# Reordering the loads between the pair products and the scan, and the work between the scan and the output passes, in a hybrid decoder layer on one core

## The chip, the cores and the metric

The kernel runs on one NeuronCore of a Trainium2 chip. The metric is the device time of one execution in microseconds (us). Five engines run their own instruction streams and meet through semaphores: TensorE (PE: matmuls and transposes), VectorE (DVE), ScalarE (ACT), GpSimd (POOL), and SyncE (SP), which here only starts DMA transfers. ACT starts DMAs too, on a queue of its own. An engine executes its stream in order: an instruction that waits holds up all that stand behind it.

## The reference

One layer, 1024 prompt tokens and 8 single decode tokens, width 1024, all in f32:

```
u    = rmsnorm(x);  proj = u @ w_in            # split into the parts below
y_a  = (silu(cz) * cb * conv3(cc * ch)) @ w_a_out
xbc  = silu(conv4(sxbc) + bias)                # x: 32 heads x 64, B and C: 4 groups x 128
dt   = softplus(sdt + dt_bias)
y    = chunked SSD scan(x, dt, -exp(a_log), B, C) + d_skip * x    # 8 chunks of 128 tokens
y_s  = (group-wise rmsnorm(y * silu(sz)) * ssm_norm_w) @ w_s_out
k, v = rmsnorm(mem) @ w_mem_kv                 # 256 memory tokens, 4 heads x 256
y_m  = (silu(mz) * softmax(q k^T / 16) v) @ w_m_out
merged = sig(g_a)*y_a + sig(g_s)*y_s + sig(g_m)*y_m
out  = rmsnorm(x + merged @ w_o)
```

The decode tokens pass the same layer with their own conv, state and memory caches. Outputs are also the conv tails, the final states (`p_ssm`, `s_ssm`) and the memory keys and values (`p_mem_k`, `p_mem_v`).

## The kernel before

Columns of a weight matrix are taken 128 at a time (a *tile*). To keep f32 precision on faster matmuls, each operand is split into a rounded high part and a low part (`uhi`, `ulo` for activations, `whi`, `wlo` for weights), and a product is three matmuls for each of eight slices of the inner dimension: `dense` does this for a tile in three *parts* of 344 tokens (`PC`), each into its own bank of `acc`, 24 matmuls a part.

The program goes through these stages, and TensorE is given work in the same order:

1. **Pairs** (`pair_step`, L1803): the conv, z and q columns, with a Strassen-like scheme; POOL splits their weights (`low_slot`, counted by `b_split`; the products are counted by `multiplied`).
2. **dt and memory keys and values**: the dt tile (`dense(pe, dt_tile)`, its weights loaded at L552 and split by POOL in `split_w`, L202 and L204), transposes of the normed memory rows (L1852), then 16 products `kv_product` (L1856), whose weights ACT rounds (`high_w`, L1013) and POOL completes (`low_w`, L831). VectorE turns the dt columns into step sizes and running sums in a long chain (L1417 to L1453); ACT stands at L1046 and L1047 until that chain has reached `dt_ready`.
3. **Scan**: 8 chunks of 4 groups (`ssd_group`, L1890; `act_group`, L1085; `dve_group`, L1566). Each group also makes one weight tile (m_z and gate columns) as filler for TensorE. VectorE makes that tile's low part in `low_main` (L1565), which stands behind `sample_step` (L1488), one 128-row slice of the decode tokens' state update, for which SP loads a slice of `state_ssm` into `sd` (L637) and B and C broadcast into `bcd` (L631).
4. **Output passes** (`out_dense`, `merge`, L1631): four passes over the output weights; in the first two, an attention step is interleaved (`scores` L1949, `softmax` L1652, `exp_scores` L1147, `turn_probs` L1958, `copy_probs` L1155, `values` L1966).

Between 2 and 3, SP's stream is one list (L580 to L641): store the running sums, load the first two groups, load the last memory weights and the first two main tiles, wait for all transposes of keys and values, issue 16 small stores of B and C rows (L605 to L610), store the keys and values (L612), and only then load the first state slice. Between 3 and 4, the list is: activations of the first pass (`first_acts`, L648, the second and third behind waits on the last state step), first output weights, `qx`, query and key slices (L673), gates, then stores of the final state and of the decode tokens' y (L696, which `rows_saved` reports), then `load_att` (L679). VectorE rounds the activations (L1606) and subtracts (`low_part`, L1599). `turn_y` (L1887) transposes the last normed y before the final states are transposed (L1934); ACT scales and stores it (`scale_y`, L1070, L1073, reported by `y_stored`). Then follow the decode tokens' norm on VectorE (L1610 to L1629, with a square root on ACT, L1144), the first softmax, and ACT's wait on `rows_saved` (L1180) ahead of the first `exp_scores`.

The arena is one block of SBUF that the stages reuse by fixed offsets. `first_buf` lies from `FIRST` on, over the keys and values, `bcd` and `sd`.

## Time and profile before

| | |
|---|---|
| median of 3 runs | 2084.57 us (2084.07 to 2085.9) |
| the profiled execution's own time | 2089.17 us |
| its span, first to last instruction | 2087.1 us |
| mean granted clock of TensorE, as a share of full speed | 0.984 |
| busy: TensorE, its weight loads, VectorE, ScalarE, GpSimd | 95%, 91%, 57%, 39%, 42% of the span |

Times in the rows below are from the span's start. A profile row of the timeline gives start, duration, engine, line, operation and operands, the count of instructions merged, and, in brackets, how long the engine had been idle just before and what ended that. The engine names are those above; `SPq` and `ACTq` are DMA issues. The granted clock has two levels here: 1.00 is 2.4 GHz and 0.50 is 1.2 GHz; a value between is a stretch that has both.

### The profile page before, as it was taken

What the parts mean: (1) busy time and instruction counts of PE and PEld (TensorE: products, weight loads), DVE (VectorE), ACT (ScalarE), POOL (GpSimd) and SP (SyncE); (2) the same over time, 40 slices, a digit from 0 to 9 for tenths busy, and PEclk for the clock granted to TensorE, in tenths of its full rate; (3) what the DMA queues carried; (4) which work ended last, traced back from release to release, by engine and by line L of the source; (5) the groups of instructions that cost most, each with busy time, mean ns of one, the idle gap of its engine ahead of it and who ended that gap; (6) DMA issues with size and microseconds to landing.
All of it is one profiled execution on the core that took longest, in us unless ns stands there. A gap on an engine that the chain in (4) does not pass through costs nothing.

```text
span 2087.1 us, 40357 instructions
## 1 busy us (share of the span) xinstructions
PE 1981.3 (95%) x13942; PEld 1898.0 (91%) x13942; DVE 1187.9 (57%) x2076; ACT 813.7 (39%) x1509; POOL 870.7 (42%) x568
## 2 busy tenths in 40 slices
PE   3999999999999999787999999999779999999998
PEld 2999999999999999786999999999769999999986
DVE  6445445544543444454888888888842557564433
ACT  6444444444433333242666666666511202000011
POOL 5788887887877777260000000000122223222800
PEclk9999999999999999898999999999989999999999
DMA  5233332333312211355656676666764796654221
GB/s 140 67 117 101 101 117 85 116 100 106 101 50 81 64 57 57 95 171 165 193 177 213 196 214 190 194 204 194 236 199 129 237 280 191 236 182 153 59 101 72
DMA packets 343730, 299.48 MB, mean 143 GB/s; under 512 B 19751, under 2 KB 306071, under 8 KB 342609
## 3 DMA queue, kind: packets, MB, share of 16 engines
q1 hardware_dynamic: 269266, 201.14, 32.3%
q10 hardware_dynamic: 74410, 97.68, 13.8%
q8 instruction: 27, 0.44, 0.1%
q14 instruction: 27, 0.22, 0.0%
HBM read 222.50 MB, written 76.49 MB: 143 GB/s over the span
## 4 chain that ended last, share of the span: by engine, by line
PE 47%; DVE 3%; DMA 1%; issue 1%; ACT 1%; ACTq 0%; SPq 0%; DVEq 0%
PE acc L211 31%; PE pm L2019 5%; PE pm L1920 3%; PE pm L1921 1%; PE pm L1918 1%; PE pm L1949 1%; PE pm L1966 1%; DVE ulo L1599 1%; PE pm L1887 1%; PE pm L1900 1%; PE pm L1912 1%; DMA arena<-in_state_ssm 0%; ACTq L1137 0%; PE pm L2000 0%; DMA s_y<-arena 0%
## 5 line engine op out<-in xcount | busy, mean ns | idle before, releaser
L211 PE MATMUL acc<-uhi,whi 128*128 128x344 f32 x1560 | 519.7, 333 | 28.0 <-DVE wlo L1565 11.7
L211 PE MATMUL acc<-ulo,whi 128*128 128x344 f32 x1560 | 502.2, 322 | 0.0
L211 PE MATMUL acc<-uhi,wlo 128*128 128x344 f32 x1560 | 502.0, 322 | 0.0
L202 POOL TENSOR_SCALAR whi<-raw 128x1024 fp32r<-128x1024 f32 x33 | 46.3, 1403 | 884.3 <-DMA raw<-in_w_a_out 590.0
L771 POOL TENSOR_TENSOR blo<-wraw,bhi 128x512 fp32r<-128x512 f32 x240 | 344.2, 1438 | 149.3 <-ACT bhi L873 149.3
L211 PEld LDWEIGHTS acc<-uhi,whi 128*128 128x128 f32 x1560 | 297.4, 191 | 40.4 <-issue 26.5
L211 PEld LDWEIGHTS acc<-uhi,wlo 128*128 128x128 f32 x1560 | 296.8, 190 | 5.0 <-issue 4.1
L211 PEld LDWEIGHTS acc<-ulo,whi 128*128 128x128 f32 x1560 | 296.8, 190 | 0.0
L1821 PE MATMUL pm<-slo,bhi 128*128 128x258 f32 x960 | 271.6, 283 | 0.0
L1821 PE MATMUL pm<-shi,bhi 128*128 128x258 f32 x960 | 271.3, 283 | 0.0
L1821 PE MATMUL pm<-shi,blo 128*128 128x258 f32 x960 | 271.1, 282 | 0.0
L873 ACT ACTIVATE bhi<-wraw 128x512 fp32r<-128x512 f32 x240 | 151.0, 631 | 240.2 <-POOL wraw L783 95.1
L1821 PE MATMUL pm<-uhi,bhi 128*128 128x258 f32 x800 | 227.4, 284 | 7.0 <-DVE ulo L1261 7.0
L1821 PE MATMUL pm<-uhi,blo 128*128 128x258 f32 x800 | 226.7, 283 | 0.0
L1821 PE MATMUL pm<-ulo,bhi 128*128 128x258 f32 x800 | 226.5, 283 | 0.0
L1307 DVE TENSOR_TENSOR room<-pm,psb 128x258 f32<-128x258 f32 x112 | 47.6, 427 | 261.4 <-PE pm L1821 238.8
L1821 PEld LDWEIGHTS pm<-shi,bhi 128*128 128x128 f32 x960 | 181.9, 189 | 0.1
L1821 PEld LDWEIGHTS pm<-slo,bhi 128*128 128x128 f32 x960 | 181.8, 189 | 0.0
L1821 PEld LDWEIGHTS pm<-shi,blo 128*128 128x128 f32 x960 | 181.6, 189 | 0.0
L1821 PEld LDWEIGHTS pm<-uhi,bhi 128*128 128x128 f32 x800 | 152.3, 190 | 7.3 <-DVE ulo L1261 7.3
L1821 PEld LDWEIGHTS pm<-uhi,blo 128*128 128x128 f32 x800 | 152.3, 190 | 0.0
L1821 PEld LDWEIGHTS pm<-ulo,bhi 128*128 128x128 f32 x800 | 152.1, 190 | 0.0
(315 smaller groups left out, 4065.5 us busy)
## 6 DMA issues: line engine op xcount, KB each, us to landing
wraw<-in_w_in SPq DMA_DIRECT2D x80, 512.0 KB, 4.7
raw<-in_w_in SPq DMA_DIRECT2D x33, 512.0 KB, 4.2
stage<-s_g SPq DMA_DIRECT2D x32, 516.0 KB, 4.1
arena<-s_cs SPq DMA_DIRECT2D x32, 512.0 KB, 5.8
s_g<-stage ACTq DMA_DIRECT2D x24, 516.0 KB, 2.8
s_xbc<-room ACTq DMA_DIRECT2D x24, 512.0 KB, 2.7
raw<-in_w_mem_kv SPq DMA_DIRECT2D x16, 512.0 KB, 4.0
arena<-s_xbc SPq DMA_DIRECT2D x32, 256.0 KB, 4.2
```

Source lines behind the costliest of these rows:

```text
L202: pool.tensor_scalar(whi[r][:], raw[r][:], 1.0, 0.0, ALU.mult, ALU.add).then_inc(w_high[r], 1)
L211: mm = pe.matmul(out, w[r][:, k, :], a[:, k, c0:c0 + n], start=k == 0 and s == 0, stop=k == KT - 1 and s == 2)
L771: pool.tensor_tensor(slot(blo, j), source_of(b, j), slot(bhi, j).bitcast(F32), ALU.subtract).then_inc(b_split, 1)
L873: act.activation(slot(bhi, j), source_of(b, j), ACT.Copy).then_inc(b_high, 1)
L1307: dve.tensor_tensor(piece(dst, q), bank[SUMS[b][s_of][q]][:, 0:QC], piece(other, q), ALU.add).then_inc(added, 1)
L1599: dve.tensor_tensor(ulo[:, :, cols], acts_buf(b, p) if b < 4 else merged[:, :, cols], uhi[:, :, cols].bitcast(F32), ALU.subtract).then_inc ...
L1821: mm = pe.matmul(bank[to[q]][:, 0:QC], w[:, j * KH + k, :], m, start=first and k == 0 and i == 0, stop=k == KH - 1 and i == 2, skip_group_ ...
L1887: tr = pe.transpose(pm[1][:, k * P:(k + 1) * P], gyn[:, k * P:(k + 1) * P], ident[:])
L1900: tr = pe.transpose(pm[3][:, k * P:(k + 1) * P], xg[b][:, k, :], ident[:])
L1912: tr = pe.transpose(pm[2][:, k * P:(k + 1) * P], zg[b][:, k, :], ident[:])
L1920: pe.matmul(pm[4][:, h * HD:(h + 1) * HD], mm_[:, h, :], xdt[:, h * HD:(h + 1) * HD], start=True, stop=True)
L2019: mm = pe.matmul(pm[2 * q + h][0:n, :], x[:, k, bass.ds(a * P, n)], w[:, half], start=k == 0 and s == 0, stop=k == KT - 1 and s == 2)
```

## The change

Between pairs and scan:

- SP loads the dt tile as soon as the pairs' weights are split, ahead of its wait for the last product but one; the memory rows follow.
- The B and C rows are transposed and copied earlier (a TensorE transpose behind the dt tile, a VectorE copy behind the dt chain). Their 16 small stores move ahead of the first main tile's load; group 0's and group 1's loads move behind the last memory weights, which go first.
- The first state slice is loaded when the last key and value transpose is done, ahead of `bcd` and of the stores of keys and values, which move behind both.

Between scan and output passes:

- `first_buf[1]` moves to the third weight slot, so that only the third part of the activations waits for the last state step. The first output weights and `qx` are loaded ahead of that wait, and the first queries and keys wait for the last z transpose and not for the last y transpose.
- ACT rounds the activations (`high_first`), two parts of them inside the last scan group ahead of `scale_y`; VectorE subtracts between the steps of the last group's norm.
- TensorE transposes the final states first, then does the first scores, then the first output tile part by part, with the last y transpose between its first and second part and the decode tokens' sums between its second and third.
- VectorE does the first softmax and the first merge ahead of the decode tokens' norm; ACT does the first exponentials ahead of that norm's square root, and its wait on `rows_saved` moves behind them. TensorE's first `turn_probs` waits for the end of the decode norm's reads (`qx_copied`).

The diff, cut to its core (moved functions and loop bounds that follow from the above are left out):

```diff
-        first_buf = [view(KT, PC, at=FIRST + p * KT * PC) for p in range(NP)]
+        first_buf = [view(KT, PC, at=FIRST), slot2[:, 0:KT * PC].rearrange("p (k n) -> p k n", n=PC), view(KT, PC, at=FIRST + KT * PC)]
...
+            sp.wait_ge(b_split, NB_STEPS * PAIRS)
+            load_w(sp, dt_tile, w_in[:, :, O_DT:O_DT + P])
             sp.wait_ge(multiplied, 2 * NJ * (PAIRS - 1) + 2 * 6)
             for m in range(NM // P):
                 sp.dma_start(xr[m], I["mem_prompt"][0, m * P:(m + 1) * P, :]).then_inc(rows_in[m], 16)
             sp.dma_start(mwb, I["mem_norm_w"].to_broadcast([P, D])).then_inc(small_in, 16)
-            sp.wait_ge(b_split, NB_STEPS * PAIRS)
...
+            for m in range(NM // P):
+                sp.wait_ge(normed[m], STEPS + 1)
...
+            load_w(sp, kv_tile(4, 0), kv_src(12))
             sp.wait_ge(dd_ready, 2)
             sp.dma_start(s_dd, dd[0:HEADS, :, :]).then_inc(cs_saved, 16)
-            for g in range(2):
-                load_xz(0, g)
-            load_w(sp, kv_tile(4, 0), kv_src(12))
             load_w(sp, kv_tile(4, 1), kv_src(13))
             sp.wait_ge(cs_saved, 80)
-            for g in range(2):
-                load_cs(0, g)
+            load_w(sp, kv_tile(4, 2), kv_src(14))
             for e in range(2):
                 part = slice(e * HD, (e + 1) * HD)
                 sp.dma_start(dec_dd[part, :, :, :], s_dd[e::2].unsqueeze(0).to_broadcast([HD, ZT, 2, NB])).then_inc(dec_in, 16)
-            load_w(sp, kv_tile(4, 2), kv_src(14))
             load_w(sp, kv_tile(5, 0), kv_src(15))
-            for m in range(2):
-                load_w(sp, main_tile(0, m), cols_of(MAIN[m], 0))
-
+            load_cs(0, 0)
+            load_xz(0, 0)
+            sp.wait_ge(par_copied, 7)
+            for c in range(NCH):
+                for s in range(2):
+                    r0 = (s * GROUPS + c // 2) * NB
+                    sp.dma_start(s_bc[c, s], bcr[r0:r0 + NB, :]).then_inc(bc_saved, 16)
+            load_w(sp, main_tile(0, 0), cols_of(MAIN[0], 0))
+            load_cs(0, 1)
+            load_xz(0, 1)
+            load_w(sp, main_tile(0, 1), cols_of(MAIN[1], 0))
             for b in range(3):
                 sp.wait_ge(kv_evac[b], 5 + (b == 1) + OPEN)
             sp.dma_start(s_kt.rearrange("(t p) m -> p t m", p=P), kv_t[:, 0:KT, :]).then_inc(bc_saved, 16)
-            sp.wait_ge(pre_copied, 11)
-            for c in range(NCH):
-                for s in range(2):
-                    r0 = (s * GROUPS + c // 2) * NB
-                    if c % 2 == 0:
-                        sp.dma_start(s_bc[c, s], bcr[r0:r0 + NB, :]).then_inc(bc_saved, 16)
-                        sp.dma_start(s_bc[c + 1, s], bcr[r0:r0 + NB, :]).then_inc(bc_saved, 16)
-            for s, dst in enumerate(("p_mem_k", "p_mem_v")):
-                sp.dma_start(O[dst][0, 0].rearrange("(a m) h d -> m a (h d)", m=P), kv_tok[:, s, :, :]).then_inc(kv_saved, 16)
+            sp.wait_ge(pre_turned, 9)
+            def state_in(k):
+                sp.dma_start(sd, ssm_in[bass.ds(k * P, P)]).then_inc(sd_in, 16)
+            state_in(0)
             sp.wait_ge(bc_saved, 16 * 17)
+            def store_kv():
+                sp.wait_ge(pre_copied, 10)
+                for s, dst in enumerate(("p_mem_k", "p_mem_v")):
+                    sp.dma_start(O[dst][0, 0].rearrange("(a m) h d -> m a (h d)", m=P), kv_tok[:, s, :, :]).then_inc(kv_saved, 16)
...
+                        if first and g == 0:
+                            store_kv()
+                            continue
...
-            first_acts(0)
-            sp.wait_ge(sd_step, 80 + OPEN)
-            first_acts(1)
-            sp.wait_ge(sd_saved, 16 * 16 + OPEN)
+            for p in range(2):
+                first_acts(p)
+            for r in range(2):
+                load_w(sp, out_tile(0, 0, r), out_w(0)[:, :, r * P:(r + 1) * P])
+            sp.dma_start(qx, s_q[:, SEQ:].rearrange("(t p) b -> p t b", p=P)).then_inc(S["qx_in"], 16)
+            sp.wait_ge(sd_step, 79 + OPEN)
             first_acts(2)
...
-            for r in range(2):
-                load_w(sp, out_tile(0, 0, r), out_w(0)[:, :, r * P:(r + 1) * P])
-            sp.dma_start(qx, s_q[:, SEQ:].rearrange("(t p) b -> p t b", p=P)).then_inc(S["qx_in"], 16)
-            sp.wait_ge(y_turned, 32 + OPEN)
+            sp.wait_ge(z_turned, 32)
+            sp.wait_ge(h_added, 32)
...
+            def high_first(p):
+                act.wait_ge(act_in[p], 16)
+                last_piece(act, 0, p)
+                act.activation(uhi[:, :, p * PC:(p + 1) * PC], first_buf[p], ACT.Copy).then_inc(S["act_high"], 1)
...
+                if end:
+                    for p in range(2):
+                        high_first(p)
                 if not first:
                     scale_y(c if g else c - 1, (g - 1) % GROUPS)
...
-                act_group(NCH - 1, g, nxt=g < 2)
+                act_group(NCH - 1, g, nxt=g < 2, end=g == GROUPS - 1)
             square_y(NCH * GROUPS - 1)
+            def copy_h(n):
+                act.wait_ge(S["h_final"], n + 1)
+                act.activation(pso[:, 4 * n:4 * n + 4, :], pm[(3, 4, 2, 3)[n]][:, :].rearrange("p (a b) -> p a b", b=P), ACT.Copy).then_inc(S["h_copied"], 1)
+            for n in range(3):
+                copy_h(n)
             norm_y(NCH * GROUPS - 1)
-            scale_y(NCH - 1, GROUPS - 1)
+            copy_h(3)
+            high_first(2)
+            scale_y(NCH - 1, GROUPS - 1, 4)
 
...
-            act.wait_ge(gy_ready, 32 + OPEN)
-            for n in range(4):
-                act.wait_ge(S["h_final"], n + 1)
-                act.activation(pso[:, 4 * n:4 * n + 4, :], pm[n + (n > 1)][:, :].rearrange("p (a b) -> p a b", b=P), ACT.Copy).then_inc(S["h_copied"], 1)
-            act.wait_ge(S["dec_step"], 3)
-            act.activation(dec_rs, dec_ms, ACT.Sqrt).then_inc(S["dec_root"], 1)
             act.wait_ge(y_stored, 16 * 32 + OPEN)
             load_acts(1)
...
+            exp_scores(0, 0)
+            act.wait_ge(S["dec_step"], 3)
+            act.activation(dec_rs, dec_ms, ACT.Sqrt).then_inc(S["dec_root"], 1)
             act.wait_ge(S["rows_saved"], 16)
-            with act.Fori(0, 3) as i:
+            copy_probs(0, 0)
+            save_att(0, 0)
+            with act.Fori(1, 3) as i:
...
+            dve.wait_ge(par_turned, 3)
+            dve.tensor_copy(bcr[0:64, :], pm[1][0:64, 0:P]).then_inc(par_copied, 1)
...
-            for g in range(GROUPS):
-                dve_group(NCH - 1, g, g == GROUPS - 1)
+            for g in range(GROUPS - 1):
+                dve_group(NCH - 1, g)
+            operands(NCH - 1, GROUPS - 1)
+            skip_part(NCH - 1, GROUPS - 1)
+            sample_output(NCH - 1, GROUPS - 2)
+            outputs(NCH - 1, GROUPS - 1)
+            low_part(0, 0)
+            inverse_root(NCH - 1, GROUPS - 1)
+            low_part(0, 1)
...
+            low_part(0, 2)
...
+            softmax(0, 0)
+            merge(0, 0, 0)
             dve.wait_ge(S["dec_summed"], 1)
...
-            for p in range(NP):
-
-                dve.wait_ge(act_in[p], 16)
-                last_piece(dve, 0, p)
-                cols = slice(p * PC, (p + 1) * PC)
-                dve.tensor_copy(uhi[:, :, cols], first_buf[p]).then_inc(S["act_high"], 1)
-                low_part(0, p)
...
+            merge(0, 0, 1)
+            gate_att(0, 0)
+            dve.wait_ge(S["h_saved"], 16)
+            with dve.Fori(1, 3) as i:
                 softmax(i, 0)
...
+            pe.wait_ge(tip_step, 9)
+            pe.transpose(pm[1][0:64, 0:P], bcx.rearrange("p t b -> p (t b)"), ident[:]).then_inc(par_turned, 1)
...
-            turn_y(NCH - 1, GROUPS - 1)
-
-            pe.wait_ge(h_added, 33)
-            pe.wait_ge(gyn_ready, 32 + OPEN)
-            pe.wait_ge(y_out, 128 + OPEN)
-            for n in range(4):
-                for k in range(4):
-                    tr = pe.transpose(pm[n + (n > 1)][:, k * P:(k + 1) * P], hT[:, n, k * P:(k + 1) * P], ident[:])
-                tr.then_inc(S["h_final"], 1)
-            pe.wait_ge(S["dec_sq_done"], 1)
-            pe.matmul(pm[2][:, 0:P], ones[:], dec_sq.rearrange("p t b -> p (t b)"), start=True, stop=True).then_inc(S["dec_summed"], 1)
-            pe.wait_ge(S["qx_in"], 16)
-            pe.transpose(pm[2][0:64, P:2 * P], qx.rearrange("p t b -> p (t b)"), ident[:]).then_inc(S["qx_turned"], 1)
-            pe.wait_ge(S["h_copied"], 2)
-            def out_dense(b, i, r):
+            def out_dense(b, i, r, parts=range(NP)):
+                dense(pe, out_tile(b, i, r), acts=(S["act_split"], b * NP), parts=parts)
...
+            pe.wait_ge(h_added, 33)
+            pe.wait_ge(gy_ready, 32 + OPEN)
+            for n in range(4):
+                if n == 3:
+                    pe.wait_ge(S["h_copied"], 1)
+                for k in range(4):
+                    tr = pe.transpose(pm[(3, 4, 2, 3)[n]][:, k * P:(k + 1) * P], hT[:, n, k * P:(k + 1) * P], ident[:])
+                tr.then_inc(S["h_final"], 1)
+            pe.wait_ge(y_out, 124 + OPEN)
+            scores(0, 0)
+            out_dense(0, 0, 0, parts=(0,))
+            pe.wait_ge(S["h_copied"], 2)
+            turn_y(NCH - 1, GROUPS - 1, 4)
+            out_dense(0, 0, 0, parts=(1,))
+            pe.wait_ge(S["h_copied"], 3)
+            pe.wait_ge(S["dec_sq_done"], 1)
+            pe.matmul(pm[2][:, 0:P], ones[:], dec_sq.rearrange("p t b -> p (t b)"), start=True, stop=True).then_inc(S["dec_summed"], 1)
+            pe.wait_ge(S["qx_in"], 16)
+            pe.transpose(pm[2][0:64, P:2 * P], qx.rearrange("p t b -> p (t b)"), ident[:]).then_inc(S["qx_turned"], 1)
+            out_dense(0, 0, 0, parts=(2,))
+            pe.wait_ge(S["h_copied"], 4)
+            pe.wait_ge(S["dec_step"], 1)
+            pe.wait_ge(S["qx_copied"], 1)
+            pe.wait_ge(y_out, 128 + OPEN)
+            turn_probs(0, 0)
+            out_dense(0, 0, 1)
+            values(0, 0)
             for half in range(2):
-                with pe.Fori(0, 4) as i:
+                with pe.Fori(1 - half, 4) as i:
                     scores(i, half)
                     out_dense(half, i, 0)
                     turn_probs(i, half)
```

## Rows read from the trace of the kernel before

**Rows 1.** Waits of TensorE: who for whom, us in total, times, longest.

```profile
PE pm L1958 <- DVE arena L1663: 12.7, 1, 12.7
...
PE pm L211 <- POOL wlo L831: 5.8, 3, 2.8
```

**Rows 2.** Timeline of TensorE from the pairs' end to the scan's second group.

```profile
875.74 0.63 PE L211 MATMUL acc<-uhi,whi 128*128 128x344 f32 x1 [11.03 <-POOL wlo L204]
...
886.02 1.91 PE L1852 MATMUL pm<-ident,arena 128*128 128x128 f32 x16
...
920.36 0.38 PE L211 MATMUL pm<-mhi,whi 128*128 128x256 f32 x1 [2.76 <-POOL wlo L831]
...
956.42 0.91 PE L1900 MATMUL pm<-ident,arena 128*128 128x128 f32 x4 [1.74 <-DVE arena L1474]
...
982.22 0.65 PE L211 MATMUL acc<-uhi,whi 128*128 128x344 f32 x1 [11.73 <-DVE wlo L1565]
```

**Rows 3.** Timeline of TensorE from the scan's end on.

```profile
1503.32 1.12 PE L1887 MATMUL pm<-ident,arena 128*128 128x128 f32 x4 [8.03 <-ACT arena L1084]
...
1540.01 1.96 PE L1958 MATMUL pm<-ident,arena 128*128 128x128 f32 x8 [12.67 <-DVE arena L1663]
...
1557.43 3.62 PE L1949 MATMUL pm<-arena 128*128 128x256 f32 x16
```

**Rows 4.** Windows: stretch, its length, busy time of each engine, granted clock, DMA.

```profile
870.00:875.00 5.00, 0.00 (x0) 0.00 (x0) 4.96 (x5) 2.34 (x2) 3.71 (x2) 0.50 0.56 197
```

**Rows 5.** The chain that ended last: one scan group's 48 products, undisturbed.

```profile
1005.83 7.55 PE acc L211 x48
```

**Rows 6.** Timelines of POOL and of ACT, pairs to memory products.

```profile
871.21 1.85 POOL L202 TENSOR_SCALAR whi<-raw 128x1024 fp32r<-128x1024 f32 x1 [23.80 <-DMA raw<-in_w_in]
...
864.75 0.39 ACT L917 ACTIVATE room<-pm 128x258 f32<-128x258 f32 x1 [0.99 <-PE pm L1821]
...
916.17 0.21 ACT L1047 ACTIVATE arena<-arena 32x8 f32<-32x8 f32 x1 [5.84 <-DVE arena L1448]
```

**Rows 7.** Timeline of VectorE, memory rows to the first state step.

```profile
872.08 6.13 DVE L1397 TENSOR_TENSOR hist_s<-hist_s,par 128x192 f32<-128x192 f32 x3
...
887.42 2.48 DVE L1408 TENSOR_TENSOR mlo<-pm,mhi 128x512 fp32r<-128x512 f32 x4 [7.23 <-ACT mhi L1023]
...
977.41 1.23 DVE L1488 TENSOR_TENSOR arena<-arena 128x1024 f32<-128x1024 f32 x1 [15.54 <-DMA arena<-in_state_ssm]
```

**Rows 8.** Timeline of SP's DMA issues, pairs to scan.

```profile
861.86 0.83 SPq L549 DMA_DIRECT2D arena<-in_mem_prompt  x2
...
922.81 2.34 SPq L195 DMA_DIRECT2D raw<-in_w_mem_kv  x2
...
956.40 0.32 SPq L609 DMA_DIRECT2D s_bc<-arena  x1
...
966.81 0.82 SPq L637 DMA_DIRECT2D arena<-in_state_ssm  x1
```

**Rows 9.** Timeline of SP's DMA issues, scan to output passes.

```profile
1473.10 25.46 SPq L648 DMA_DIRECT2D arena<-s_a  x3
...
1526.64 0.39 SPq L696 DMA_DIRECT2D s_y<-arena  x1
...
1543.86 0.37 SPq L673 DMA_DIRECT2D arena<-s_q  x1
```

**Rows 10.** By line, L696 and then L1073: from issue to landing.

```profile
DMA to landing us min/median/max: 8.3/8.3/8.3
...
DMA to landing us min/median/max: 2.4/4.8/7.7
```

**Rows 11.** By line, L1599 and L1131: duration in ns, minimum, median, maximum.

```profile
L1599 DVE TENSOR_TENSOR ulo<-arena,uhi x12: 3024/3036/5101, 1505.2 to 1990.1; 128x2752 fp32r<-128x2752 f32 x12
...
L1131 ACT ACTIVATE uhi<-arena x9: 2487/2509/2521, 1637.9 to 1987.5; 128x2752 fp32r<-128x2752 f32 x9
```

**Rows 12.** Timelines of VectorE and ACT at the first softmax.

```profile
1523.11 0.28 DVE L1610 TENSOR_REDUCE arena<-pm 128x32 f32<-128x128 f32 x1
...
1535.18 1.28 ACT L1153 ACT_TABLE_LOAD   x1 [11.09 <-DMA s_y<-arena]
```

103 lines of the change are left out of this document (48 added, 55 removed).

## The prediction

> **What bounds the kernel now.** I read the page first: TensorE is busy nearly all the span, so what can be won is its idle time and the clock that idle time costs. The waits of TensorE then name who ends that idle time, the timeline of TensorE says where it lies, and the windows and the chain say what it does to the clock. The reader is to see three clusters. At the pairs' end TensorE stands 11.03 us for POOL's split of the dt weights; at the scan's second group 11.73 us for VectorE's low part of a main tile; around the scan's end 8.03 us for the last norm and 12.67 us for the first softmax [rows 2, 3]. Smaller ones lie among the memory products, 5.8 us in three waits [rows 1], and ahead of the first group, 1.74 us [rows 2]. These sum to about 51 us; everywhere else TensorE runs without a break. So the question at each place is which wait ends next when the named one is gone. I keep to the clock of the trace of before and call a shift negative when work comes earlier.
>
> **A, pairs to memory products.** POOL had been idle 23.80 us when it began the dt split at 871.21 [rows 6], so the pairs' weights were all split at 847.4. The load stood behind the memory rows, which SP issued at 861.86 [rows 8], and landed by 871.21, so 9.4 us after those. Issued at 847.4, and as slow as that, it lands by 856.8; the split takes at most the 4.5 us from 871.21 to TensorE's start at 875.74, and is done at 861.3. TensorE's products end at 864.71 (875.74 less 11.03). What is late next is ACT's last read-out, which ends at 865.14 [rows 6]. The 11.03 us become 0.4: -10.6.
>
> The 48 products of the dt tile's first two parts took 10.28 us (875.74 to 886.02 [rows 2]); undisturbed, as many take 7.55 [rows 5]. The granted clock had fallen to 0.50 while TensorE stood [rows 4]; without the gap it doesn't fall, -2.7 more. So the memory transposes can start at 872.7, 13.3 us earlier. The memory rows are in time: VectorE goes on to L1397, behind their norms, at 872.08 [rows 7].
>
> Not all of it is kept. The memory products need VectorE's low parts (L1408), which ended at 889.90, 3.9 us after the transposes began [rows 2, 7]: at the earliest 876.6 now. But ACT reads those transposes only behind the silu of the decode tips, and the tips are L1397, ended at 878.2 [rows 7], and some small adds. If L1397 stays as slow and the adds take 2 us, L1408 ends near 884; POOL's dt split, beside which it ran, is now gone, so I take 879, nearer the early end. The long VectorE chain of the step sizes starts behind L1408 and keeps its length. ACT waits for it at L1047, 5.84 us before [rows 6], and the 2.76 us of TensorE at 920.36 follow from that [rows 2]. They stay, and all behind them shifts with the chain: **A = -10.9, between -6 and -13.3.**
>
> **B, memory products to the scan.** Behind 920.36 are the other 3.0 us of the three waits: TensorE waits for the last memory weights, issued at 922.81 behind the stores of the running sums and six group loads [rows 1, 8]. The new order issues the first of them straight behind those stores, some 2.7 us sooner, enough to end most of it. Against that, 16 small stores at 0.32 us each, 5.1 us of SP's time [rows 8], now stand ahead of the first main tile's load, on which TensorE's next product hangs. Between +2 (they cost all, the waits go) and -4 (they are hidden behind the products, and the clock gains a little), I take -2. The 1.74 us ahead of L1900 are VectorE's copies of keys and values and stay.
>
> The large wait: the state slice was issued at 966.81 and VectorE began with it at 977.41, 10.6 us later [rows 7, 8], behind two stores of a megabyte each. From there, three state instructions and the low part took 4.8 us to TensorE's start at 982.22. Now the slice is issued when the last transpose is done, 1.74 us before 956.42, at 954.7 [rows 2]. With the same 10.6 us it lands at 965.3, and the low part is ready at 970.1. TensorE comes to need it at 970.49 (982.22 less 11.73). All 11.73 go, even with the slow landing; `bcd`, issued next, has a microsecond or two more before it costs anything, and each one beyond costs one. The 24 products behind that gap no longer run at the low clock: half of A's 2.7, -1.4 as an estimate. The stores of keys and values are now hidden behind the first group. **B = -2 - 11.7 - 1.4 = -15.1, between -10 and -18.**
>
> **C, scan to output passes.** TensorE's last scan product ends at 1495.3 (1503.32 less 8.03 [rows 3]). ACT rounds a part in 2.51 us [rows 11]; two of them, 5.0, go into the time in which it waited for the last y, and cost nothing as long as that wait is there. The final states need the last y, for which I give half of the 8.03 us (the other half is the norm): 1499.3. Sixteen transposes and the first scores, 3.6 us for the scores by the steady row [rows 3] and, partly at the low clock, as much for the transposes, then part 0 (half of 7.55) and the y transpose: about 1511.5. ACT scales y and issues its store (an estimate: 1.6 us for four small activations and an issue), and the landing takes 2.4 to 7.7, median 4.8 [rows 10]: 1518. ACT issues the next activations, 1 us, and only then does the exponentials; from their table load to the end of the softmax it is 4.8 us (1535.18 to 1540.01 [rows 3, 12]): 1523.9. TensorE has finished the first output tile at 1519.6 and stands. And it stands on: `turn_probs` now waits for the decode norm, which took 3.5 us from L1610 to the store [rows 9, 12], and stands behind the first merge (three multiplications of 344 columns, for which I give 1.4) and gets a table load (1.28) for its root, because ACT comes from exponentials. That gives 1530.1 where it was 1540.01: -9.9.
>
> Now what follows is late. The decode y is stored at 1530 and not at 1526.64; with 8.3 us [rows 9, 10] it lands at 1538.3. SP then goes through its list, 8.9 us before from that landing (1534.9) to the next queries at 1543.86: issue at 1547.2, landing some 4.8 later by the nearest row, 1552. TensorE comes to the next scores 17.4 us behind `turn_probs` [rows 3], at 1547.5, and would wait 4.5 us: -5.5. Against that, in before the next activations were loaded at the same time as that store and that list; they are now issued near 1519 and out of the way, so store and list should be quicker, and with 4.5 us less the wait is gone. **C = -7.5, between -3 and -10.**
>
> In C also lies the place where a rule speaks against the change. The subtraction of one part takes 3.0 us alone and up to 5.1 beside POOL's splits of the first output weights [rows 11]. Those weights come earlier now, so the splits move off the subtractions and into the last scan group, where POOL did nothing; VectorE loses there what it lost here, some 2 us a split, most of it while TensorE works through its main tile. I count nothing for it. The Trainium skill, "SBUF — State Buffer", section "Who interferes with whom", says that a VectorE instruction with two SBUF inputs and a GpSimd instruction that reads SBUF exclude each other for a whole instruction, and the loser fully blocks. The trace agrees as far as the 5.1 beside the 3.0. By that rule VectorE could lose a whole split at the worst moment, and the sum would be 2055.5 in place of 2051.
>
> **The sum.** -10.9 - 15.1 - 7.5 = -33.5. The profiled execution took 2089.17 us in all, 2.07 around its span, so 2055.7 for such an execution. It lies 4.6 above the median of the runs, 2084.57, and the gaps are no part of that: 2084.57 - 33.5 = **2051**.
>
> **The rivals.**
> 1. *The first softmax gives C back.* If the last y lands as slowly as 7.7 us, and store and list stay at 8.3 and 8.9, C is -3: 2055.6; were the new order no better than the old there, C is 0: 2058.6. For: `turn_probs` hangs on a longer chain than before. Against: in before, all three subtractions and the 8.3 us of the decode y's store lay ahead of the first exponentials [rows 9, 10, 12]; neither does now.
> 2. *POOL holds VectorE in the last scan group.* One split of 4.5 us [rows 6] late at the last y: 2055.5. For: 5.1 beside 3.0. Against: TensorE has 7.55 us of main-tile products there as cover.
> 3. *B's wait moves on.* The 16 stores cost all 5.1 us, and `bcd`, a megabyte, lands some 5 us behind the state slice: B is near -6, 2060. Against: the 12 us by which the slice comes sooner.
> 4. *More than forecast.* L1408 ends at 876.6, the 16 stores are hidden, the next queries are in time: -13.3 - 18 - 10 = -41.3, 2043.
> 5. *Slower.* ACT, in its one stream, now waits in the last scan group for the first two parts of activations, ahead of `scale_y`. That place is reached near 1492, and from about 1495 each microsecond of delay costs one. With 33 us to lose, it decides if the second part lands after some 1530. For: nothing else is ahead of so much work. Against: SP came to the first of them at 1473.10, and only the waits on the state spread the three over 25.46 us [rows 9]. Price 38 us or more: 2089.
> 6. *It does not do what it says:* the waits were on something behind the named instruction, and the same gaps come back: 2084.6. Against: POOL's 23.80 us idle and VectorE's 15.54 [rows 6, 7].
>
> **How the numbers follow.** Forecast (2046 to 2056 about 2051) 0.55; rival 1, 0.13; rival 2, 0.07; rival 3, 0.07; rival 4, 0.12; rival 5, 0.04; rival 6, 0.02. A measurement of this kernel can tell about 0.2%, 4.2 us, from no change. Faster: the first five, 0.94; same 0.02; slower 0.04. The range runs from rival 4's 2043, a microsecond beyond, to the sum of the late bounds, -6 - 10 - 3 = -19, 2065.6, trimmed to 2063: it leaves out rivals 5 and 6 and the tails.
>
> **What would show it.** Right: TensorE starts the dt tile within a microsecond of the pairs' end, at clock 1.00; it waits 0 to 4 us for L1408; no wait of over 2 us between the first and second scan group; a wait near 10 us ahead of the first `turn_probs`, ended by VectorE's copy behind the decode norm and not by the softmax; a wait of 0 to 5 us for the second scores. Wrong: the dt chain longer than before (A), a wait for `whi` of the first main tile above 5 us (B), or a gap between last scan product and first scores above 10 us (C, rivals 2 and 5).

## The result, and the profile after

Median 2055.39 us (2053.88 to 2055.5, 4 runs) against 2084.6 us (2084.07 to 2085.9, 4 runs) for the kernel before on the same chip: a ratio of 0.9857, 95% interval 0.984 to 0.9874, or 29.2 us. The forecast was 2051, range 2042 to 2063. The profiled executions stand further apart: 2089.17 and 2055.33 us, 33.8 us, where the terms summed to 33.5.

The waits of TensorE after (who for whom, us in total, times, longest), the six largest behind the pairs:

```profile
PE pm L1970 <- DVE stage L1683: 8.7, 1, 8.7
PE pm L1986 <- DVE arena L1568: 6.0, 1, 6.0
PE pm L211 <- POOL wlo L839: 3.4, 1, 3.4
PE acc L211 <- DVE wlo L1487: 2.4, 1, 2.4
PE acc L211 <- DVE ulo L1608: 2.2, 1, 2.2
PE pm L1881 <- DVE mlo L1429: 1.7, 1, 1.7
```

The 11.03 at the dt tile and the 11.73 at the second group [rows 2] are gone. The timeline of TensorE after shows where the rest lies; its rows stand in the order of [rows 2, 3], with line numbers of the changed kernel:

```profile
866.52 0.40 PE L211 MATMUL acc<-uhi,whi 128*128 128x344 f32 x1 [0.52 <-issue]
...
874.13 1.91 PE L1876 MATMUL pm<-ident,arena 128*128 128x128 f32 x16
...
911.42 0.38 PE L211 MATMUL pm<-mhi,whi 128*128 128x256 f32 x1 [3.41 <-POOL wlo L839]
...
935.68 0.64 PE L211 MATMUL acc<-uhi,whi 128*128 128x344 f32 x1 [2.36 <-DVE wlo L1487]
...
947.33 0.66 PE L1926 MATMUL pm<-ident,arena 128*128 128x128 f32 x4 [1.74 <-DVE arena L1495]
...
960.42 0.42 PE L211 MATMUL acc<-uhi,whi 128*128 128x344 f32 x1 [0.60 <-DVE wlo L1586]
...
1470.65 1.08 PE L1947 MATMUL pm<-arena 128*128 128x512 f32 x2
...
1477.73 3.87 PE L1986 MATMUL pm<-ident,arena 128*128 128x128 f32 x16 [6.00 <-DVE arena L1568]
1482.07 3.69 PE L1961 MATMUL pm<-arena 128*128 128x256 f32 x16 [0.47 <-issue]
...
1506.51 1.94 PE L1970 MATMUL pm<-ident,arena 128*128 128x128 f32 x8 [8.68 <-DVE stage L1683]
...
1524.98 3.62 PE L1961 MATMUL pm<-arena 128*128 128x256 f32 x16
```

Against [rows 2, 3]: the memory transposes come 11.9 us earlier (874.13, 886.02), the fourth row of memory products 8.9 (911.42, 920.36), the first group's transposes 9.1 (947.33, 956.42), the second group's main tile 21.8 (960.42, 982.22), the scan's last product 23.6 (its end is 1471.73; it was 1495.3), the first `turn_probs` 33.5, the second scores 32.5, and the end of the span 33.9. This execution's pairs ended 1.3 us later than those of before (866.00, 864.71), so A is 1.3 better than these differences say.

The windows, with the columns of [rows 4], confirm the part of A that is clock: 48 products from 866.52 to 874.13, 7.6 us as in [rows 5], at clock 1.00 where [rows 4] had 0.50.

```profile
866.00:874.00 8.00, 7.48 (x48) 7.51 (x49) 6.57 (x7) 6.80 (x10) 1.56 (x1) 1.00 0.73 256
...
1506.50:1512.00 5.50, 5.49 (x22) 5.50 (x23) 0.00 (x0) 1.08 (x2) 0.00 (x0) 0.50 0.45 89
```

The second row is the stretch behind the 8.68 us: TensorE works without a break, at a granted clock of 0.50, which is 1.2 GHz.

VectorE, in the order of time. At 872.62 the three instructions that took 6.13 us beside POOL's dt split [rows 7] take 3.23. At 955.62 the state step waits for B and C (`s_bc`), not for the state slice. In the scan's last group two products over 128x1024 take 3.4 us. Then the softmax division, the decode norm from its first sum, and the copy on which `turn_probs` waits:

```profile
872.62 3.23 DVE L1418 TENSOR_TENSOR hist_s<-hist_s,par 128x192 f32<-128x192 f32 x3
...
879.00 2.48 DVE L1429 TENSOR_TENSOR mlo<-pm,mhi 128x512 fp32r<-128x512 f32 x4 [1.13 <-ACT mhi L1031]
...
955.62 1.22 DVE L1509 TENSOR_TENSOR arena<-arena 128x1024 f32<-128x1024 f32 x1 [2.83 <-DMA arena<-s_bc]
...
1464.32 3.42 DVE L1548 TENSOR_TENSOR arena<-arena 128x1024 f32<-128x1024 f32 x1
...
1469.11 3.38 DVE L1517 TENSOR_TENSOR arena<-arena 128x1024 f32<-128x1024 f32 x1
...
1500.20 1.22 DVE L1659 TENSOR_TENSOR arena<-arena,stage 128x1024 f32<-128x1024 f32 x1
...
1502.61 0.28 DVE L1664 TENSOR_REDUCE arena<-pm 128x32 f32<-128x128 f32 x1
...
1506.03 0.27 DVE L1683 COPY stage<-pm 64x128 f32<-64x128 f32 x1
```

POOL's splits of the first output weights, and by line the usual time of that first product (ns, minimum, median, maximum):

```profile
1463.95 2.72 POOL L204 TENSOR_TENSOR wlo<-raw,whi 128x1024 fp32r<-128x1024 f32 x1
...
1468.73 2.67 POOL L204 TENSOR_TENSOR wlo<-raw,whi 128x1024 fp32r<-128x1024 f32 x1
```

```profile
L1548 DVE TENSOR_TENSOR arena<-arena x32: 1217/1226/3421, 951.0 to 1464.3; 128x1024 f32<-128x1024 f32 x32
```

Each slow product began right behind a start of a split and ended 2.2 us late, about what that split still had to run (2.3). The same product takes 1.23 us at the median of its 32.

SP's issues: the sixteen small stores stand ahead of the first main tile's load; and the decode y's store (1506.13) stands ahead of the next queries (1517.77):

```profile
922.67 5.49 SPq L602 DMA_DIRECT2D s_bc<-arena  x16
928.27 0.41 SPq L195 DMA_DIRECT2D raw<-in_w_in  x1
...
945.63 0.37 SPq L612 DMA_DIRECT2D arena<-in_state_ssm  x1
...
1506.13 0.39 SPq L704 DMA_DIRECT2D s_y<-arena  x1
...
1517.77 0.37 SPq L683 DMA_DIRECT2D arena<-s_q  x1
```

### The profile page after: what moved, and what is told of

It reads as the page before. It is cut to its first block, busy times and chain, and to the rows that moved or that the text cites. A ratio compares the mean times of both kernels' runs of the same rounds, so it can differ in the third digit from the quotient of the medians.

```text
span 2053.2 us, 40326 instructions
## 1 busy us (share of the span) xinstructions
PE 1979.5 (96%) x13942; PEld 1896.3 (92%) x13942; DVE 1178.5 (57%) x2073; ACT 821.5 (40%) x1513; POOL 867.7 (42%) x568
## 4 chain that ended last, share of the span: by engine, by line
PE 88%; DVE 5%; DMA 2%; POOL 1%; issue 1%; ACT 1%; SPq 1%; ACTq 1%; DVEq 0%; POOLq 0%
PE acc L211 32%; PE pm L1845 31%; PE acc L1845 8%; PE pm L2058 5%; PE pm L1946 3%; PE pm L1961 1%; PE pm L1978 1%; PE pm L1947 1%; PE pm L1944 1%; PE pm L1913 1%; PE pm L1926 1%; PE pm L1938 1%; ACTq L1159 1%; POOL slo L813 0%; DVE arena L1462 0%
## 5 line engine op out<-in xcount | busy, mean ns | idle before, releaser
L211 PEld LDWEIGHTS acc<-uhi,whi 128*128 128x128 f32 x1560 | 296.5, 190 | 17.9 <-issue 13.1
```

What stands on the lines that cost most here:

```text
L211: mm = pe.matmul(out, w[r][:, k, :], a[:, k, c0:c0 + n], start=k == 0 and s == 0, stop=k == KT - 1 and s == 2)
```

## Experiments

All times are medians; the kernel before ran beside each on the same chip. Rows with the same time in the column "before" come from one chip; the changed kernel itself ran on the first chip of all (the section on the result) and on the one with 2085.85, so elsewhere an edit is compared with it through the ratio.

| kernel | us | before | ratio, 95% interval |
|---|---|---|---|
| part A alone | 2077.28 | 2086.64 | 0.9952 (0.9935 to 0.9969) |
| part B alone | 2069.8 | 2086.64 | 0.9916 (0.9899 to 0.9932) |
| part C alone | 2078.7 | 2086.64 | 0.9959 (0.9945 to 0.9973) |
| changed kernel, second chip | 2052.3 | 2085.85 | 0.9829 (0.981 to 0.9848) |
| + small stores behind | 2050.45 | 2085.85 | 0.982 (0.9801 to 0.984) |
| + norm between | 2052.68 | 2085.85 | 0.9834 (0.9815 to 0.9852) |
| + exponential later | 2054.26 | 2085.85 | 0.9839 (0.982 to 0.9859) |
| + splits behind the scan | 2050.14 | 2087.69 | 0.9825 (0.981 to 0.9841) |
| + scores first | 2055.46 | 2087.69 | 0.9855 (0.9835 to 0.9875) |
| + stores, norm, scores | 2052.1 | 2087.69 | 0.9828 (0.9812 to 0.9843) |
| + stores, norm, splits | 2045.42 | 2087.74 | 0.9803 (0.9787 to 0.9818) |

### The kernel before, again

> The kernel before, profiled a second time, to see where the 4.6 us lie by which its profiled execution (2089.17) was above the median of its runs (2084.6). Theory (a): they lie in one of the waits that the change removes, so that the sum of the forecast was made against waits that are 4 to 5 us shorter in most executions; then one of the gaps of 11.03, 11.73, 8.03 or 12.67 us is that much shorter here, and the span is near 2082.5. Theory (b), the forecast's: they are spread or outside the gaps; then the four gaps are within 1 us of the first profile.

Its one execution took 2083.99 us. The four gaps were there as in [rows 2, 3]:

```profile
875.90 0.62 PE L211 MATMUL acc<-uhi,whi 128*128 128x344 f32 x1 [10.27 <-POOL wlo L204]
...
981.09 0.66 PE L211 MATMUL acc<-uhi,whi 128*128 128x344 f32 x1 [11.80 <-DVE wlo L1565]
...
1502.10 0.69 PE L1887 MATMUL pm<-ident,arena 128*128 128x128 f32 x2 [8.03 <-ACT arena L1084]
...
1538.79 1.96 PE L1958 MATMUL pm<-ident,arena 128*128 128x128 f32 x8 [12.66 <-DVE arena L1663]
...
1556.16 3.62 PE L1949 MATMUL pm<-arena 128*128 128x256 f32 x16
```

None differs from the first profile by more than 0.8 us, so theory (b) holds for this pair. The second scores came at 1556.16, 1.3 us ahead of [rows 3], but the end of the span 5.2 us ahead: the other 3.9 lie behind the second scores, in TensorE's waits for VectorE during the decode tokens' attention and the last passes. The first profile has 1.28, 0.89, 0.79 and 3.55 us there, this one 2.31 in all.

### Each part alone

Part A is the first hunk of the loads (it also has SP's wait for the normed memory rows, ahead of the small loads):

```diff
+            sp.wait_ge(b_split, NB_STEPS * PAIRS)
+            load_w(sp, dt_tile, w_in[:, :, O_DT:O_DT + P])
             sp.wait_ge(multiplied, 2 * NJ * (PAIRS - 1) + 2 * 6)
```

> The early load of the dt tile alone. Theory (the forecast's A): 10.9 us less than before, between 6 and 13.3, so 2073.7; TensorE starts the dt tile within 1 us of the pairs' end. Rival (the gain of one stage is given back behind it): the step-size chain on VectorE or the waits ahead of the scan take it, less than 5 us.

-9.4 us, near the -10.9 of the forecast. In its trace TensorE starts the dt tile 0.52 us behind the pairs' end; the gap at the second group, which this part leaves alone, is 13.56 us where [rows 2] has 11.73.

Part B is SP's list from the memory weights to `store_kv`, with the earlier transpose and copy of the B and C rows:

```diff
+            load_w(sp, kv_tile(4, 0), kv_src(12))
...
+            sp.wait_ge(pre_turned, 9)
...
+            state_in(0)
...
+                            store_kv()
```

> The order of loads and stores between the memory products and the scan alone. Theory (the forecast's B): 15.1 us less, between 10 and 18, so 2069.5; the state slice lands before TensorE needs the second group's weights. If theory (a) on the 4.6 us holds for this place, about 10.5 us less.

-16.8 us, against -15.1. Its trace has no wait of TensorE of 0.3 us or more between the first and the second group, and one of 3.58 us at the first main tile.

Part C is all between scan and output passes:

```diff
+                if end:
+                    for p in range(2):
+                        high_first(p)
...
+            scores(0, 0)
+            out_dense(0, 0, 0, parts=(0,))
...
+            softmax(0, 0)
+            merge(0, 0, 0)
             dve.wait_ge(S["dec_summed"], 1)
```

> The order from the scan to the output passes alone. Theory (the forecast's C): 7.5 us less, between 3 and 10, so 2077; a wait near 10 us ahead of the first transposes of probabilities. Rival 1 (the softmax gives it back): 0 to 3 us less. If the three parts don't touch each other, the gains of these three runs add up to the change's 29.2.

-7.9 us, against -7.5. Its trace has the wait that the theory named, 8.98 us ahead of the first `turn_probs`, for VectorE's copy behind the decode norm. The three sum to -34.1 us, where the whole change measured -29.2 and -33.6: whether the parts help or hinder one another these runs can't tell.

### The changed kernel on a second chip

> The changed kernel as it is, on the same chip as the three kernels beside it, as their base. 2055 to 2056; 29 to 33 us below the kernel before.

2052.3 us (2049.95 to 2055.52), 33.6 us below the kernel before. The intervals of 29.2 and 33.6 us overlap, and executions of one kernel scatter by 5 us here, so the two can be the same difference. The profile of this run has the changed kernel's waits at the same places; two of its rows serve as fixed points below:

```profile
865.45 0.40 PE L211 MATMUL acc<-uhi,whi 128*128 128x344 f32 x1 [0.52 <-issue]
...
1521.70 3.72 PE L1961 MATMUL pm<-arena 128*128 128x256 f32 x16
```

Its second scores come 3.3 us sooner than in the first profile of the changed kernel (1524.98), and yet its execution ended no sooner (2055.52): behind them TensorE waits 7.4 us for VectorE, against 3.5.

### The sixteen small stores

```diff
             load_xz(0, 0)
-            sp.wait_ge(par_copied, 7)
-            for c in range(NCH):
-                for s in range(2):
-                    r0 = (s * GROUPS + c // 2) * NB
-                    sp.dma_start(s_bc[c, s], bcr[r0:r0 + NB, :]).then_inc(bc_saved, 16)
             load_w(sp, main_tile(0, 0), cols_of(MAIN[0], 0))
             load_cs(0, 1)
             load_xz(0, 1)
             load_w(sp, main_tile(0, 1), cols_of(MAIN[1], 0))
+            sp.wait_ge(par_copied, 7)
+            for c in range(NCH):
+                for s in range(2):
+                    r0 = (s * GROUPS + c // 2) * NB
+                    sp.dma_start(s_bc[c, s], bcr[r0:r0 + NB, :]).then_inc(bc_saved, 16)
```

> The changed kernel with one thing moved: SyncE issues the sixteen small stores of B and C of the decode part (with their wait for VectorE's copy) behind the loads of the first two main tiles, not ahead of the first. Theory (the sixteen stores still hold the first main tile back, as they did before, so that the prediction's 2 us for them were not gained): the tile is asked for 5.5 us earlier, the 2.36 us wait for its low parts goes, and with it the low clock that follows; 2 to 4 us less than the changed kernel (2051 to 2053). Rival (it is the weight buffer or the load's landing that ends the wait, or the stores then land late for the broadcast load of B and C that ends last ahead of the second group): under 1 us either way.

TensorE, from the fourth row of memory products to the first group:

```profile
913.47 0.38 PE L211 MATMUL pm<-mhi,whi 128*128 128x256 f32 x1 [3.62 <-POOL wlo L839]
...
945.27 0.86 PE L1926 MATMUL pm<-ident,arena 128*128 128x128 f32 x4 [1.74 <-DVE arena L1495]
```

There is no wait for the main tile between them, and the stretch is 31.80 us, against 35.91 (911.42 to 947.33) in the changed kernel, 4.1 us less: the 2.36 us of the wait and the low clock behind it. One pair of profiles overstates how exactly this is known. In the four other profiles with the stores ahead (`after_again` and the runs on the norm, the splits and the scores) the stretch takes 33.80 to 37.08 us, in the two others with the stores behind, 31.65 and 31.83: so the stores cost 2.0 to 5.4 us at this place. B and C still end the wait of the state step. The theory holds at its place; for the whole it isn't shown. The second scores come at 1525.15, no sooner than in the changed kernel (1524.98), mainly since the fourth row began 2.1 us later here and the first scores took 5.82 us in place of 3.69; the profiled executions end alike (2055.28, 2055.33). The medians, 1.9 us apart, are within the scatter.

### The norm between the halves of the softmax

```diff
                 dve.tensor_scalar(anx, amx, -1.0, None, ALU.mult).then_inc(S["att_step"], 1)
+                between()
                 dve.wait_ge(S["att_exp"], (u + 1) * 4 + OPEN)
...
-            softmax(0, 0)
+            softmax(0, 0, decode_norm)
...
+            act.wait_ge(S["dec_step"], 3)
+            act.activation(dec_rs, dec_ms, ACT.Sqrt).then_inc(S["dec_root"], 1)
             act.wait_ge(y_stored, 16 * 32 + OPEN)
             load_acts(1)
             exp_scores(0, 0)
```

> The changed kernel with the decode rows' norm taken out of the way: VectorE does it between the maximum and the division of the first softmax, where it waits 10.2 us for ScalarE anyway, and ScalarE takes the norm's square root ahead of the first exponentials (one change of its function table less). Theory (the 8.7 us that TensorE waits ahead of the first transposes of the probabilities are set by that norm behind the softmax, not by the softmax): the transposes start when the division ends, about 5 us earlier (wait about 3.6 us), and the whole is 4 to 5 us shorter, about 2050.5. Rival (it gets the time back at the second scores, whose queries are loaded behind the decode rows' store, or at the first copies of the probabilities): 2 us or less.

```profile
1475.63 1.73 PE L1988 MATMUL pm<-ident,arena 128*128 128x128 f32 x7 [6.01 <-DVE arena L1568]
...
1500.26 1.09 PE L1972 MATMUL pm<-ident,arena 128*128 128x128 f32 x4 [3.94 <-DVE arena L1660]
...
1520.02 3.72 PE L1963 MATMUL pm<-arena 128*128 128x256 f32 x16 [1.60 <-DMA arena<-s_kt]
```

Counted from the state transposes, `turn_probs` comes at 24.6 us and not at 28.8, and it now waits for the softmax division. So of the 8.68 us 4.7 were set by the norm, and the 3.94 that are left by the softmax. Then the second scores wait 1.60 us for keys: the decode y's store, issued here right behind the two loads of the next activations, takes 8.7 us to land where it took 3.0 in the changed kernel. TensorE's waits behind 1700 us sum to 7.3 us where the changed kernel's profile had 3.5, and the end is nearly the same (2054.69, 2055.33). The theory holds at its place; at the end the rival has the size right (2 us or less), but only the 1.60 us are at the place that it named: the second scores still come 5.0 us sooner (1520.02, 1524.98). The rest went in the waits behind 1700 us, and whether the edit lengthens those isn't shown: the unchanged kernel's second profile has 7.4 us there too.

### The decode step's exponential, later

```diff
+            for j in range(3):
+                kv_turn(2, j)
             act.wait_ge(dt_ready, 1)
             act.activation(dd[0:HEADS, 0, :], da[0:HEADS, QT:], ACT.Exp).then_inc(dd_ready, 1)
-            with act.Fori(2, 4) as i:
-                for j in range(3):
-                    kv_turn(i, j)
+            for j in range(3):
+                kv_turn(3, j)
```

> The changed kernel with ScalarE's exponential of the decode step (which waits for the end of VectorE's chain on dt) behind the third row of key and value tiles in place of ahead of it. Theory (the 3.4 us that TensorE waits at the fourth row, part of which the prediction booked as gone, come from ScalarE standing in that wait with the roundings of three tiles behind it): 2 to 3.4 us less than the changed kernel, 2052 to 2053.5. Rival (GpSimd's three splits then run beside VectorE's chain and lengthen it, or the fifth row's load, which stands behind the chain's stores on SyncE's queue, comes late): under 1 us, with the wait moved to the fifth row.

The theory fell. TensorE's wait goes to the fifth row and grows from 3.41 to 5.80:

```profile
923.16 0.57 PE L211 MATMUL pm<-mhi,whi 128*128 128x256 f32 x1 [5.80 <-POOL wlo L839]
```

VectorE's chain shows why. With POOL splitting beside nearly all of it, eight of its steps take 14.31 us, and a small one 2.38:

```profile
892.79 14.31 DVE L1463 SCALAR_TENSOR_TENSOR arena<-arena 128x264 f32<-128x264 f32 x8
...
907.59 2.38 DVE L1465 TENSOR_SCALAR arena<-arena 128x264 f32<-128x264 f32 x1
```

In the changed kernel the same two rows are:

```profile
895.27 10.09 DVE L1462 SCALAR_TENSOR_TENSOR arena<-arena 128x264 f32<-128x264 f32 x8
...
905.86 0.30 DVE L1464 TENSOR_SCALAR arena<-arena 128x264 f32<-128x264 f32 x1
```

The chain ends later, and with it SP's stores of the running sums and the loads behind them (914.00 for 908.37). In the changed kernel POOL splits beside the chain too, but ACT's early wait ends that at 903.20: a step of the eight takes 0.43 us by itself and up to 2.6 beside a split, so the last ones are quick there. Here further splits follow at 904.41 and 907.28.

The Trainium skill, "SBUF — State Buffer", section "Who interferes with whom", counts among the instructions that can take the port pair shared with GpSimd also a VectorE tensor_scalar, when its operands allow a two-port mode; the 2.38 beside 0.30 us agree, with a split that had begun 0.31 us earlier (907.28).

### The splits behind the scan

```diff
             for b in range(PASSES - 1):
+                if b == 0:
+                    pool.wait_ge(gy_ready, 32 + OPEN)
                 with pool.Fori(0, 4) as i:
```

> The changed kernel, with GpSimd made to wait for the last product of the scan before it rounds and splits the first two tiles of the output weights. Theory (the scan's last group is some 2 us late because these splits run beside VectorE's products, as the second rival had it): VectorE's product over 128 x 1024 in that group is back from 3.42 to about 1.2 us, the last y comes about 4 us sooner after the group's start, and TensorE's wait for it shrinks from 6.0 to 2 to 4 us; the splits now meet VectorE's subtractions of the activations, which go from 3.0 to as much as 5.1 us and give part of it back. 0 to 3 us less than the changed kernel, 2050 to 2055. Rival (the products are slow for another reason): 3.42 stays, and the first product of the output pass waits for its low parts, 2 to 4 us longer.

VectorE in the last scan group:

```profile
1461.80 1.23 DVE L1550 TENSOR_TENSOR arena<-arena 128x1024 f32<-128x1024 f32 x1 [0.26 <-ACT arena L1110]
...
1463.54 1.22 DVE L1519 TENSOR_TENSOR arena<-arena 128x1024 f32<-128x1024 f32 x1
```

TensorE's wait for the last y, and for the decode norm:

```profile
1473.04 3.66 PE L1988 MATMUL pm<-ident,arena 128*128 128x128 f32 x16 [4.11 <-DVE arena L1570]
...
1500.24 1.94 PE L1972 MATMUL pm<-ident,arena 128*128 128x128 f32 x8 [6.84 <-DVE stage L1685]
```

3.42 and 3.38 are 1.23 and 1.22, and the wait is 1.9 us shorter. VectorE now stands idle ahead of its outputs for TensorE's products, so no more was to be had. The subtractions did not pay for it as expected: they keep 3.02 us, and it is POOL's rounding beside them that stretches (3.45 and 3.90 us). VectorE loses on small instructions between them instead: one over 128x1 took 2.22 us for 0.16, one over 128x128 2.45 for 0.29. What of this reached TensorE is at most a wait of 0.81 us for the third low part. So the second rival's mechanism is shown, at 1.9 us in this pair of profiles (the wait is 5.5 to 6.0 us in all six profiles that have the splits in the scan and the state transposes ahead of the scores, and 4.11 and 4.12 in the two with the splits behind it).

### The first scores ahead of the state transposes

```diff
             pe.wait_ge(h_added, 33)
+            pe.wait_ge(y_out, 124 + OPEN)
+            scores(0, 0)
             pe.wait_ge(gy_ready, 32 + OPEN)
```

> The changed kernel with TensorE's first scores moved from behind the transposes of the final states to ahead of them, into the 6.0 us in which it waits for the scan's last y. Theory (that wait is idle time that the change left on TensorE's queue): the scores, 3.3 us, start when the last state is updated, some 1.5 us ahead of the last y, so that 2 to 3 us of them disappear; 2050 to 2053, with the first transposes of the probabilities as long behind the state transposes as the rest of the chain (decode norm, softmax) allows. Rival (the late waits in the attention over the decode rows give it back): the transposes of the probabilities come 2 to 3 us earlier, and the end stays within 1 us.

The theory fell:

```profile
1478.56 5.64 PE L1961 MATMUL pm<-arena 128*128 128x256 f32 x16 [10.27 <-DMA arena<-s_kt]
```

The keys were issued at 1470.13 and took 8.4 us to land; the last y was there first (1474.2). The state transposes then stood behind the scores, and ACT's copies and third rounding behind those. So the scores can't use the 6.0 us as long as their keys are asked for this late; no run asked for them sooner.

### Moves together

> The changed kernel with three of the moves together: the sixteen small stores behind the first main tiles, the decode rows' norm between the halves of the first softmax, the first scores ahead of the state transposes. If the places add up, 3 + 3 + 2 us less than the changed kernel up to the second scores, and 4 to 8 us at the end, 2045 to 2050; if the late waits of the attention over the decode rows take back what comes there early, 1 to 4 us at the end, 2049 to 2053, with longer waits of TensorE for VectorE behind 1750 us.

2052.1 us. The first scores again waited 10.50 us for the keys. `turn_probs` came at 1499.88, 6.6 us ahead of the changed kernel's, and the second scores at 1519.08, 5.9 ahead, with 3.40 us of waiting for keys; the profiled execution ended 2.0 us ahead (2053.32). The three did not add up at the end, and one of them, the scores, had brought nothing alone.

> The changed kernel with the sixteen small stores behind the first main tiles, the decode rows' norm between the halves of the first softmax, and GpSimd's first two splits of the output weights behind the scan. The three runs with one of these showed 2 to 4 us at the first main tile, 1.9 us at the scan's last y and 4 us at the first transposes of the probabilities. If the end follows, 2044 to 2048 and a ratio to the kernel before of 0.979 to 0.982; if the waits behind 1750 us and the second scores take back what the earlier transposes bring, as they did with the norm moved alone, 2047 to 2051.

2045.42 us (2044.63 to 2051.7): with the splits in place of the scores, 42.3 us below the kernel before, where the change itself gave 29.2 and 33.6. Its interval of the ratio lies below that of the change in the first comparison and overlaps it in the second. The timeline of TensorE shows all three at their places:

```profile
943.12 0.66 PE L1930 MATMUL pm<-ident,arena 128*128 128x128 f32 x4 [1.73 <-DVE arena L1497]
...
1470.26 2.18 PE L1990 MATMUL pm<-ident,arena 128*128 128x128 f32 x12 [4.12 <-DVE arena L1570]
...
1494.67 1.82 PE L1974 MATMUL pm<-ident,arena 128*128 128x128 f32 x8 [4.05 <-DVE arena L1662]
```

`turn_probs` at 1494.67 is 11.8 us ahead of the changed kernel's; 10.7 of them are left at the end of the profiled execution (2044.63 against 2055.33). Against the other profile of the changed kernel the two distances are 9.8 and 10.9 us.

## Why the prediction was right, step by step

The places and the waits that end them came out as forecast; that the sizes did so too is in part luck, since errors inside B and inside C cancel.

**A (forecast -10.9).** The gap went to 0.52 (forecast 0.4), and the clock did not fall. The memory transposes came 13.2 us earlier, counted from the pairs' end (forecast 13.3). The low parts ended at 881.48, 2.5 us later than the 879 taken, with 1.3 of it from the pairs; POOL's dt split was gone from beside the decode tips, as the prediction had it, but its first memory split (872.44, 2.50 us) still ran there. The dt chain behind them kept its length (26.3 us before, 25.8 after, from there to ACT's exponential), as did the stall it causes, 3.41 for 2.76. A was -8.9 on the span's clock and -10.2 from the pairs' end; alone, -9.4.

**B (forecast -15.1).** The state slice was right in its effect: from the first group's transposes to the second's main tile it is 13.1 us, where it was 25.8. The step "`bcd` has a microsecond or two more before it costs anything" proved to be the edge: B and C land last, and cost 0.60 us. The mis-sized term is the -2 for the memory weights and the sixteen stores. The three waits of 5.8 us [rows 1] left 3.4, and the stores took it all: 2.36 us, and some 1.4 more by the low clock while the first main tile ran (9.91 us from its start to the next wait, at clock 0.83; 8.54 before, at 1.00). Worth -0.2, by the shift at the first group's transposes (9.1, against A's 8.9). The clock term, given as -1.4, was more, 3.9 us (the second group's transposes come at 964.30, where before had 988.43: 24.1 us earlier, less the 9.1, less 11.1 of the gap). Of these, 2.3 lie behind the old gap, where the term was meant (3.9 us for 6.2, at clock 1.00 for 0.58), and 1.6 ahead of it, where none was booked (12.5 us for 14.1, at 1.00 for 0.88). The two errors cancel: from the fourth row to the scan's last product it is -14.6 (23.6 less 8.9, before rounding), and -16.8 alone.

**C (forecast -9.9 at `turn_probs`, -7.5 behind it).** Measured from the scan's last product it is -9.9 (33.5 less 23.6), and the wait that shows it is the expected one, 8.68 us for VectorE's copy behind the decode norm. Three steps inside are off and cancel, so that the match of -9.9 is luck. The last y came some 2 us late, since POOL's splits were counted at nothing. The first scores thus began 10.3 us behind the last scan product, where 7.6 was worked out: beyond the 10 us that the prediction had named as a sign that C was wrong, for its rivals 2 and 5, and rival 2 was indeed at work. The softmax ended 1.1 us later than worked out. And the norm behind it took 5.1 and not 6.2 us. At the second scores the prediction took off 2.4 for a wait that it put between 0 and 4.5. There was none: the decode y landed in 3.0 us, not in the 8.3 of [rows 10], with the loads of the next activations issued 10.5 us ahead of it (1495.61) and not right before. What was lost there, 1.1 us, is granted clock: 0.50 for the first 5.5 us behind the 8.68, where before had 0.62 in its first 5. C at the second scores is so -8.9 (32.5 less 23.6), where -7.5 was forecast, and -7.9 alone.

**Rivals.** The first did not come about. The second did, as a part: 1.9 us and not 4.5, and the timeline of the splits experiment shows it. The Trainium skill, "SBUF — State Buffer", section "Who interferes with whom", has a VectorE product with both inputs in SBUF shut out by a GpSimd instruction that reads SBUF for the whole of it; 3.42 beside 1.23 us agree, and so does its rule for who loses, the one that issues second: VectorE's product began 0.37 us behind POOL's split (1464.32, 1463.95), and in the splits experiment POOL's rounding 0.47 us behind VectorE's subtraction (1473.28, 1472.81). The third is half true (B and C do land last), at 0.6 us. The fifth, with ACT blocked by the activations, did not occur: it rounded the two parts at 1469.05 to 1473.94, done 3.8 us before TensorE's wait ended. The median alone, 2055.39, would fit the prices of the first and second rivals (2055.6, 2055.5) better than the forecast; it is the timelines that tell them apart.

**The sum.** The first pair of profiles bears out -33.5 by -33.8, and part of that is luck, since their ends move with the late waits. From the pairs' end to the second scores, where no late wait lies, the two profiles of the kernel before have 692.72 and 690.53 us and the two of the changed kernel 658.98 and 656.77: 31.6 to 36.0 us less, 33.8 in the mean. So the terms hold up to there. The step that was off is the next one, from the profile to the median: "It lies 4.6 above the median of the runs, and the gaps are no part of that". The gaps are no part of it, as the repeated profile shows. But the prediction took the 4.6 for something that a usual execution of either kernel lacks, and in the first set of runs the changed kernel did not lack it: its profiled execution took 2055.33 us and its median is 2055.39, 4.4 above the forecast. TensorE's waits behind the second scores, of which the prediction says nothing ("everywhere else TensorE runs without a break"; there are also 37.5 us of waits in the first 54 us, which the change doesn't touch), sum to 6.5 and 2.3 us in the profiles of the kernel before and to 3.5 and 7.4 in those of the changed kernel. On the second chip the median was 2052.3, 33.6 below the kernel before. What decides how long these late waits are, from 1.6 to 7.4 us in the other thirteen profiles, was not settled, and with one profile for each edit it isn't shown whether an edit moves them.

## What to carry to other kernels

Where a stall has one cause, sum its length and the clock that it costs, then ask at each place which wait ends next: the three parts came to 34.1 us apart, and to 29.2 and 33.6 together. Price small issues on the queue that they are put on (16 stores, 2 to 5 us of TensorE's time at the first main tile), and look at what an early load wakes on another engine: GpSimd's splits cost 1.4 to 1.9 us once they ran beside VectorE's last scan group. When executions scatter by 5 us, judge an edit by the distance between two fixed points in the trace, close around the place, and not by the median alone; and ask a second profile of the unchanged kernel how far that distance moves by itself (35.91 and 37.08 us at the first main tile).

## What the runs showed that was not expected

The landing of one and the same small store (the decode y) was 8.3 us before, 3.0 after, and 8.7 with the norm moved ahead, where it again stood behind the two loads of the next activations. An engine's wait can protect another: ACT's wait for the step sizes kept POOL off the end of VectorE's chain, and without it eight steps took 14.31 in place of 10.09 us. The 10.09 are long already, since one of these steps takes 0.43 us by itself: POOL lengthens the chain that A took as given, in the kernel before (9.94) as in the changed one, and no run held POOL off all of it. And the loser of such an overlap is not always VectorE: beside its subtractions of 3.02 us POOL's rounding took 3.45 and 3.90 us.
